# An empty pass of TensorE through its loop over the items, and the alpha*h products moved behind the first gather, in a two-layer decoder with grouped experts

**Trace summary.** The page is one execution under the profiler, slowest core; times in us unless marked ns, Lnnn a source line. Parts: engine busy times, 40 slices in busy tenths (PEclk is TensorE's granted clock), DMA queues, the critical chain, the costliest instruction groups (busy, mean ns, idle before and its releaser), DMA issues.

```text
span 1347.7 us, 17071 instructions
## 1 busy us (share of the span) xinstructions
PE 1113.3 (83%) x6068; PEld 563.5 (42%) x6069; DVE 318.5 (24%) x803; ACT 182.2 (14%) x373; POOL 4.6 (0%) x12
## 2 busy tenths in 40 slices
PE   7999977799977768679799995999998966677775
PEld 5676533344433323224577653444443332223232
DVE  0444541011111111112354463001111111111113
ACT  2223310010001000001223330100001000000100
POOL 0000000000000000000000000000000000000000
PEclk9999988899988889889799997999999988888888
DMA  9913349899999999999931431766989999999994
GB/s 362 376 56 148 143 167 426 341 426 427 430 428 429 429 428 428 429 428 424 419 142 63 178 138 55 270 238 223 426 314 387 428 428 429 428 428 428 429 429 200
DMA packets 34712, 444.84 MB, mean 330 GB/s; under 512 B 4080, under 2 KB 4336, under 8 KB 5872
## 3 DMA queue, kind: packets, MB, share of 16 engines
q1 hardware_dynamic: 33520, 440.10, 78.8%
q0 software_dynamic: 1152, 4.19, 0.9%
HBM read 443.23 MB, written 1.05 MB: 330 GB/s over the span
## 4 chain that ended last, share of the span: by engine, by line
PE 59%; DMA 32%; issue 5%; DVE 3%; SPq 1%; ACT 0%; DVEq 0%; ACTq 0%
DMA ring<-in_w_up_dram 17%; DMA ring<-in_w_down_dram 14%; PE lo L573 11%; PE lo L677 9%; PE lo L561 9%; PE acc L462 8%; PE acc L440 5%; PE lo L548 4%; PE acc L536 3%; PE acc L629 1%; PE lo L536 1%; PE acc L514 1%; PE lo L502 1%; PE acc L736 1%; PE lo L491 1%
## 5 line engine op out<-in xcount | busy, mean ns | idle before, releaser
L573 PE MATMUL lo<-ring,work 128*32 128x512 f32 x2112 | 276.3, 672 | 150.5 <-DMA ring<-in_w_up_dram 131.5
L573 PEld LDWEIGHTS lo<-ring,work 128*32 128x32 f32 x2112 | 68.0, 121 | 339.3 <-issue 164.7
L561 PE MATMUL lo<-ring,work 128*64 128x512 f32 x672 | 152.8, 610 | 26.4 <-issue 23.5
L548 PEld LDWEIGHTS lo<-work,h 128*128 128x128 f32 x1088 | 132.0, 195 | 53.2 <-issue 49.7
L548 PE MATMUL lo<-work,h 128*128 128x128 f32 x1088 | 148.5, 287 | 1.9 <-DVE work L1318 1.9
L677 PE MATMUL lo<-ring,work 128*128 128x512 f32 x288 | 126.9, 601 | 14.2 <-issue 14.2
L462 PE MATMUL acc<-actT,ring 128*128 128x256 f32 x512 | 119.2, 388 | 0.0
L462 PEld LDWEIGHTS acc<-actT,ring 128*128 128x128 f32 x512 | 98.4, 195 | 14.9 <-issue 1.6
L561 PEld LDWEIGHTS lo<-ring,work 128*64 128x64 f32 x672 | 48.2, 140 | 125.9 <-issue 116.7
L677 PEld LDWEIGHTS lo<-ring,work 128*128 128x128 f32 x288 | 55.2, 193 | 83.3 <-issue 83.3
L1383 DVE TENSOR_TENSOR work<-lo,work 64x512 f32<-64x512 f32 x22 | 15.0, 683 | 289.4 <-ACT work L1038 289.4
(11 more groups left out here) (195 smaller groups left out, 679.0 us busy)
## 6 DMA issues: line engine op xcount, KB each, us to landing
ring<-in_w_gate_dram SPq DMA_DIRECT2D x64, 2048.0 KB, 12.9
ring<-in_w_up_dram SPq DMA_DIRECT2D x64, 2048.0 KB, 18.6
ring<-in_w_down_dram SPq DMA_DIRECT2D x64, 2048.0 KB, 24.0
ring<-in_w_in_dram SPq DMA_DIRECT2D x24, 1024.0 KB, 25.1
ring<-in_w_out_dram SPq DMA_DIRECT2D x8, 1024.0 KB, 28.9
ln_gb<-in_ln_dram POOLq DMA_DIRECT2D x8, 512.0 KB, 8.0
cst<-in_consts_dram SPq DMA_DIRECT2D x1, 1544.0 KB, 18.4
h<-in_x_dram SPq DMA_DIRECT2D x1, 1024.0 KB, 5.2
```

What stands on the lines that cost most here:

```text
L548: mm = nc.tensor.matmul(lo[:, 2 + k // 4, (k % 4) * P:(k % 4 + 1) * P], h[:, t, k * P:(k + 1) * P], place_t[:, t], start=(k % 4 == 0 and t ...
L561: mm = nc.tensor.matmul(lo[half * W:(half + 1) * W, bank, :], lhsT, ring[:, s, at:at + 512], start=start, stop=stop, skip_group_check=True)
L573: return nc.tensor.matmul(lo[at * T:(at + 1) * T, bank, :], lhsT, ring[:, s, col:col + 512], start=start, stop=stop, skip_group_check=True)
```

**Old kernel.**

- time, median of 3 runs (lowest to highest): 1347.12 us (1346.08 to 1347.77)
- the profiled execution: its own time, its span: 1349.4 us, 1347.7 us
- TensorE matmul busy: 1113.3 us, 83% of the span
- VectorE busy, ScalarE busy: 318.5 us (24%), 182.2 us (14%)
- bytes moved, mean rate: 444.84 MB, 330 GB/s
- chain that ended last, by what: PE 59%, DMA 32%, issue 5%, DVE 3%
- weight slots' transfers on the chain: `in_w_up` 17%, `in_w_down` 14%
- layer 1: alpha\*h products; ranks begin: 804.51 us for 3.68 us; 810.69 us

**Computes.**

```python
def grouped_moe(h, w_router, b_router, w_gate, w_up, w_down):
    logits = (xt @ w_router).astype(jnp.float32) + b_router.astype(jnp.float32)
    probs = jax.nn.softmax(logits, axis=-1)
    ...   # the best group of four experts by its two highest, then the top two experts in it
    def expert_block(args):
        xblk, e = args
        a = jax.nn.silu(xblk @ w_gate[e]) * (xblk @ w_up[e])
        return a @ w_down[e]
    ...   # every token's two results, weighted by their gates, are added up

def reference(x, ...):
    h = x
    for l in range(DEPTH):
        y = hybrid_mixer(h, w_in[l], b_forget[l], g_dil[l], g_fox[l], w_out[l])
        h = layer_norm(DEEPNORM_ALPHA * h + y, ln1_g[l], ln1_b[l])
        y = grouped_moe(h, w_router, b_router, w_gate[l], w_up[l], w_down[l])
        h = layer_norm(DEEPNORM_ALPHA * h + y, ln2_g[l], ln2_b[l])
    return h
```

**Change tried.** TensorE's loop over the items is put into a loop of two rounds, `real` = 0 and 1. Round 0 runs the item loop once, over an entry of the list whose kind is 4 (`NO_KIND`): it goes through the branches, and no path does any work. Round 1 first does what stood ahead of the loop (ranks, counts, gather), with the alpha\*h products now behind the gather, and then runs the real items. The lists get an entry in front for the empty round and are filled at the kernel's start; the other engines read at shifted places. The wait for the gathered tokens stands inside each path. The diff, cut to its core:

```diff
+NO_KIND = 4
...
-        n_i = sb("n_i", [P, DEPTH], I32)
-        expert_i = sb("expert_i", [P, DEPTH * ITEMS], I32)
-        kind_i = sb("kind_i", [P, DEPTH * ITEMS], I32)
+        n_i = sb("n_i", [P, 2 * DEPTH], I32)
+        expert_i = sb("expert_i", [P, DEPTH * ITEMS + 1], I32)
+        kind_i = sb("kind_i", [P, DEPTH * ITEMS + 1], I32)
...
                 logits(1, range(KB))
-                for t in range(TB):
-                    pe.wait_ge(h_ready, 4 * l + 3 + t)
-                    seed(t)
-
-                pe.wait_ge(sel_ready, l + 1)
-                both = sel[:].rearrange("p t e -> p (t e)")
...
-                mm.then_inc(counts_done, 1)
                 turn0 = pe.snap(start + l + 1)
-                pe.wait_ge(place_ready, turn0)
-                gather(range(KB))
-                pe.wait_ge(plan_ready, l + 2)
-                n = pe.value_load(n_i[0:1, bass.ds(l, 1)], min_val=NEXP, max_val=MOST)
-                with pe.Fori(0, n) as j:
-                    g = pe.snap(start + j)
...
-                    pe.wait_ge(xg_ready, turn)
-                    with pe.If(kind < 1):
...
+                with pe.Fori(0, 2) as real:
+                    with pe.If(real > 0):
+                        pe.wait_ge(sel_ready, l + 1)
+                        both = sel[:].rearrange("p t e -> p (t e)")
...
+                        mm.then_inc(counts_done, 1)
+                        pe.wait_ge(place_ready, turn0)
+                        gather(range(KB))
+                        for t in range(TB):
+                            pe.wait_ge(h_ready, 4 * l + 3 + t)
+                            seed(t)
+
+                        pe.wait_ge(plan_ready, l + 2)
+                        pe.sem_inc(passed, 1)
+                    n = pe.value_load(n_i[0:1, bass.ds(2 * l + real, 1)], min_val=1, max_val=MOST)
+                    with pe.Fori(0, n) as j:
+                        g = pe.snap(start + j)
+                        turn = pe.snap(turn0 + j)
+                        at = pe.snap(real * (l * ITEMS + j + 1))
+                        expert = pe.value_load(expert_i[0:1, bass.ds(at, 1)], min_val=0, max_val=NEXP - 1)
+                        kind = pe.value_load(kind_i[0:1, bass.ds(at, 1)], min_val=0, max_val=NO_KIND)
...
+                        with pe.If(kind < 1):
+                            pe.wait_ge(xg_ready, turn)
...
                         with pe.Else():
-                            tiny_gate_up(ODD, odd_full, full)
-                        tiny_item(full, g, turn)
...
+                            last = pe.value_load(last_i[0:1, bass.ds(at, 1)], min_val=0, max_val=1)
+                            with pe.If(kind < 2):
+                                pe.wait_ge(xg_ready, turn)
...
                             with pe.Else():
...
+                                with pe.If(kind < NO_KIND):
+                                    pe.wait_ge(xg_ready, turn)
+                                    with pe.If(last > 0):
...
+            nc.vector.memset(n_i[:], 1)
+            nc.vector.memset(expert_i[:], 0)
+            nc.vector.memset(odd_i[:], 0)
+            nc.vector.memset(last_i[:], 0)
+            nc.vector.memset(kind_i[:], NO_KIND)
             nc.vector.memset(itab[:], 0.0).then_inc(plan_ready, 1)
```

More of the change, by code:

```diff
@@ L218, in build @@
         start_i = sb("start_i", [P, DEPTH + 1], I32)
-        n_i = sb("n_i", [P, DEPTH], I32)
-        expert_i = sb("expert_i", [P, DEPTH * ITEMS], I32)
-        kind_i = sb("kind_i", [P, DEPTH * ITEMS], I32)
+        n_i = sb("n_i", [P, 2 * DEPTH], I32)
+        expert_i = sb("expert_i", [P, DEPTH * ITEMS + 1], I32)
+        kind_i = sb("kind_i", [P, DEPTH * ITEMS + 1], I32)
         odd_i = sb("odd_i", [P, NEXP], I32)
-        last_i = sb("last_i", [P, DEPTH * ITEMS], I32)
+        last_i = sb("last_i", [P, DEPTH * ITEMS + 1], I32)
         v_tok = work[:, 0:2048].rearrange("p (t c) -> p t c", t=TB)
@@ L866, in _ @@
                 logits(1, range(KB))
-                for t in range(TB):
-                    pe.wait_ge(h_ready, 4 * l + 3 + t)
-                    seed(t)
-                pe.wait_ge(sel_ready, l + 1)
-                both = sel[:].rearrange("p t e -> p (t e)")
-                nc.tensor.matmul(lo[:, 0, 0:2 * NEXP], tri0[:, 0:P], both, start=True, stop=False, skip_group_check=True)
-                nc.tensor.matmul(lo[:, 0, NEXP:2 * NEXP], ones, sel[:, 0, :], start=False, stop=True,
-                                 skip_group_check=True).then_inc(ranks_done, 1)
@@ L876, in _ @@
-                for t in range(TB):
-                    mm = nc.tensor.matmul(lo[:, 1, 0:NEXP], ones, sel[:, t, :], start=(t == 0), stop=(t == 1),
-                                          skip_group_check=True)
-                mm.then_inc(counts_done, 1)
-                turn0 = pe.snap(start + l + 1)
-                pe.wait_ge(place_ready, turn0)
-                gather(range(KB))
-                pe.wait_ge(plan_ready, l + 2)
-                n = pe.value_load(n_i[0:1, bass.ds(l, 1)], min_val=NEXP, max_val=MOST)
@@ L885, in _ @@
-                with pe.Fori(0, n) as j:
-                    g = pe.snap(start + j)
[L887 to L893, removed]
-                    pe.wait_ge(xg_ready, turn)
-                    with pe.If(kind < 1):
-                        with pe.If(odd < 1):
-                            tiny_gate_up(EVEN, even_full, full)
-                        with pe.Else():
-                            tiny_gate_up(ODD, odd_full, full)
-                        tiny_item(full, g, turn)
[L901 to L905, removed]
-                            with pe.Else():
[L907 to L921, removed]
@@ new lines, in _ @@
+                turn0 = pe.snap(start + l + 1)
+                with pe.Fori(0, 2) as real:
+                    with pe.If(real > 0):
+                        pe.wait_ge(sel_ready, l + 1)
+                        both = sel[:].rearrange("p t e -> p (t e)")
+                        nc.tensor.matmul(lo[:, 0, 0:2 * NEXP], tri0[:, 0:P], both, start=True, stop=False, skip_group_check=True)
+                        nc.tensor.matmul(lo[:, 0, NEXP:2 * NEXP], ones, sel[:, 0, :], start=False, stop=True,
+                                         skip_group_check=True).then_inc(ranks_done, 1)
+                        for t in range(TB):
+                            mm = nc.tensor.matmul(lo[:, 1, 0:NEXP], ones, sel[:, t, :], start=(t == 0), stop=(t == 1),
+                                                  skip_group_check=True)
+                        mm.then_inc(counts_done, 1)
+                        pe.wait_ge(place_ready, turn0)
+                        gather(range(KB))
+                        for t in range(TB):
+                            pe.wait_ge(h_ready, 4 * l + 3 + t)
[9 more added lines that the diff above has]
+                        kind = pe.value_load(kind_i[0:1, bass.ds(at, 1)], min_val=0, max_val=NO_KIND)
+                        odd = pe.value_load(odd_i[0:1, bass.ds(expert, 1)], min_val=0, max_val=1)
+                        full = pe.snap(l * (16 * TURNS) + expert * 16 + 32)
+                        even_full = pe.snap(l * (16 * GATE_TURNS) + expert * 8 + 32)
+                        odd_full = pe.snap(l * (16 * GATE_TURNS) + expert * 8 + 24)
+                        with pe.If(kind < 1):
+                            pe.wait_ge(xg_ready, turn)
+                            with pe.If(odd < 1):
+                                tiny_gate_up(EVEN, even_full, full)
+                            with pe.Else():
+                                tiny_gate_up(ODD, odd_full, full)
+                            tiny_item(full, g, turn)
+                        with pe.Else():
+                            last = pe.value_load(last_i[0:1, bass.ds(at, 1)], min_val=0, max_val=1)
+                            with pe.If(kind < 2):
+                                pe.wait_ge(xg_ready, turn)
+                                with pe.If(odd < 1):
+                                    narrow_gate(EVEN, even_full, full)
+                                with pe.Else():
+                                    narrow_gate(ODD, odd_full, full)
+                                narrow_item(full, g, turn)
+                            with pe.Else():
+                                with pe.If(kind < NO_KIND):
+                                    pe.wait_ge(xg_ready, turn)
+                                    with pe.If(last > 0):
+                                        with pe.If(odd < 1):
+                                            wide_gate(True, EVEN, even_full, full)
+                                        with pe.Else():
+                                            wide_gate(True, ODD, odd_full, full)
+                                        wide_item(True, full, g, turn)
+                                    with pe.Else():
+                                        with pe.If(odd < 1):
+                                            wide_gate(False, EVEN, even_full, full)
```

(15 more changed lines are left out.)

**Estimate beforehand.** TensorE, behind at the head of each expert stage, was taken to bound the kernel, as the weight stream waits for its ring slots. Gains of 11 us less 5 for the pass made 6 us: 1341 us, between 1331 and 1352.

**Effect.** The edit cost 0.55% of the run time.

The kernel became slower: 1354.0 us (median of 5 runs, 1353.77 to 1355.66) against 1347.12 us, a ratio of 1.0055 with a 95% interval of 1.004 to 1.0069. (The recorded ratios differ slightly from the quotients of the medians, here 1.0051.) The profiled execution took 1353.77 us, its span is 1352.1 us, 4.4 us over that of before.

What follows compares the result with a forecast made beforehand.

Steps and rivals of the forecast that it cites:

- the 8 to 9 allowed for: Ahead of the ranks, each layer: the empty pass fills a 6.2 us stretch and overruns it by 2 to 3 us.
- a gain of 11 us: Both expert stages, before the pass is charged: about 5 us from layer 0 and about 6 us from layer 1.
- a cost of 5: Ahead of the ranks: the empty pass delays them, 2 to 3 us taken off a layer, 5 us in all.
- The idle times before the items are loading of code: TensorE's item loop: surplus idle before first-met paths (3.99, 8.17, 7.55, 9.78 us; 1.65 when met again) is code loading.
- The pass jumps to three places not yet loaded: Empty pass, between 167.38 and 173.56 us: may not finish in 6.2 us and then delays the ranks, 2 to 3 us a layer.
- Layer 0 gains about 5 us: Layer 0: first item gains nothing, two later stalls shrink; the weight stream's idle 18% of 30 us comes back.
- Layer 1 gains about 6 us: Layer 1's first item: stall gives 8.1 us, products take back about 3, a warmer clock returns 1.
- The way to a slower kernel: Loaded code doesn't stay or doesn't reach the products' code: stalls stay, 3.6 us overrun, products add about 3 a layer; 1360 us.
- Moving the products: Behind the gather, partly in the wait for the plan: alpha*h products (5.38 us, 3.68 in layer 1) fill layer 0's 3.99 us.

**Why the prediction was wrong.**

The main cause: the empty pass lasts 16 us, not the 8 to 9 allowed for (the 6.2 us of its stretch and 2 to 3 more), where TensorE had only 6 us to spare: with the products moved and no pass it waited 6.01 us there for the chosen experts. The pass holds up the ranks by 9.77 us in layer 0 and 10.19 us in layer 1. With ranks held up by 18.1 us in all and nothing else changed the kernel took 20.1 us more. The code that the pass loads ahead and the filled wait give back about 13 of the 20 us, an estimate that takes the delay at one for one; the rest is the measured loss of 6.9 us, 1354.0 against 1347.12 us. The forecast had a gain of 11 us and a cost of 5: what it had wrong was the cost, 5 us against 20.

The long branches of the kernel before, by source line (count, then shortest, median and longest duration in ns, first and last start), with the record that follows two of them, around the second and the third item of layer 0 and at the first item of layer 1:

```profile
L895 PEldq COMPARE_BRANCH  x2: 257/3399/6541, 202.8 to 212.4; - x2
L885 PEldq ALU_OP  x1: 32/32/32, 209.4 to 209.4; - x1
...
L903 PEldq COMPARE_BRANCH  x2: 80/3088/6097, 240.8 to 251.0; - x2
L885 PEldq ALU_OP  x1: 32/32/32, 247.0 to 247.0; - x1
...
L895 PEldq COMPARE_BRANCH  x1: 3513/3513/3513, 821.8 to 821.8; - x1
L903 PEldq COMPARE_BRANCH  x1: 2282/2282/2282, 826.2 to 826.2; - x1
```

Point by point:

- *The idle times before the items are loading of code, and the empty pass takes them out of the item loop.* Right for the long ones, though in layer 0 the code loaded is not that of a new path. In the kernel before, a branch of 6.54 us makes the surplus of the second item's 8.17 us and one of 6.10 us that of the third's 7.55. Both stand at the end of a path, where the line of an `If` (L895 for the tiny kind, L903 for the narrow) also records the jump out of its body, and the loop's counter (L885) comes straight after them, at 209.4 and 247.0 us: they are the jumps from the first tiny and the first narrow item to the end of the loop. In layer 1 the two long branches are the tests themselves, on the way to a wide item. Wrong for the 3.99 us before the first item of layer 0: its branch took 0.10 us, and the time went to four register loads and what surrounds them, from 181.5 to 185.0 us. The three long ones fell from 8.17, 7.55 and 9.78 us to 1.69, 1.55 and 2.62. After the whole pass the loaded code stays: the branch at the head of an item takes 4.40 us in the pass and at most 0.23 us in the items of layer 0 after it, the jumps out of their paths too.
- *The pass jumps to three places not yet loaded, as the first item of layer 1 did in 9.78 us; in 6.2 us it may not be done; 2 to 3 us a layer come off.* This is the step that failed. The three jumps were counted rightly, but priced with two: in the kernel before, the first item of layer 1 makes two long branches (3.51 and 2.28 us; the other 4 of its 9.78 us are registers and short branches), the pass three (4.40, 2.67 and 4.82 us in layer 0). The third, to the end of the loop, is the longest, and it was not in the 9.78 us; the trace of the kernel before had a price for it, the 6.54 us above. Its 4.82 us and the 1.3 us by which the other two are longer bring 9.78 to 15.9 us; measured, 15.75 us pass between logits and ranks in layer 0 and 16.16 us in layer 1. With the empty kind sent straight to the end of the loop, one long branch instead of three, this gap was 7.20 and 7.13 us, which ties the excess to the other two branches and the register load between them. But then the items loaded code again, and no gain over the change as made is shown (ratio to the kernel before 1.0052, with an interval of 1.0027 to 1.0076, against 1.0055).
- *Layer 0 gains about 5 us, by the weight stream's idle time between 252 and 282 us.* The gap closed (share 0.82 to 1.00), but the first transfer that TensorE releases was issued at 200.18 us instead of 192.24. By the rates of the stretches 182 to 262 and 262 to 300 us the stream moved 42.1 MB where it had moved 42.3 (323 GB/s x 80 us + 429 x 38 against 329 x 80 + 421 x 38). In the traces layer 1 begins at 644.45 us, before at 644.43: overrun and gain cancel, so in these two executions the gain was near 10 us, about twice the forecast. TensorE came to be 9 us ahead on the narrow items and then waited for weights.
- *Layer 1 gains about 6 us before the pass is counted.* Right in its terms: the stall gives back 7.2 us (8.1 were forecast), the products take 3.6 (3), and the first wide item's gate and up products take 27.74 instead of 29.75 us on the chain, as the clock is no longer low at their start (2, where 1 was forecast). That is 5.6 us; the 10.19 us of the pass turn it into a loss of 4.6, and between the two traces layer 1 loses 4.4.
- *The way to a slower kernel: what the pass loads does not stay, and it overruns by 3.6 us.* Half of it. The overrun came, nearly three times as long; after the whole pass the code stayed. With the empty kind sent straight to the end of the loop it did not all stay: the first tiny item's jump to the end of the loop took 5.92 us although the pass had been there, and why stays open.
- *Moving the products.* Alone it changed nothing: 1346.37 against 1346.54 us. With the pass it matters: the pass with the products where they had been took 1363.26 us. A term on each side is missing in the forecast for layer 0: with no products just ahead of it the gather took 6.42 us instead of 3.84 (granted clock 0.57 instead of 1.00), and the first item's products, now behind the moved ones, 7.07 us instead of 10.03.

Medians differ by 6.9 us, the traces by 4.4. The traced execution of before took 1349.4 us, 2.3 over its median, which is most of the difference; where in the kernel those 2 us lie no trace shows.

**What to carry to other kernels.**

An idle stretch takes loading of code for nothing only as far as the walk through the code fits in it: count every taken branch of the dry run, the jump to the end of the loop too, and price each from the long branches in the trace (2.2 to 5.1 us here ahead of the items, 5.9 to 6.5 under the full weight stream) before setting them against the stretch. Idle time that no engine ends can be looked up at the branch instructions: a record of microseconds instead of a fifth of one says what it is, and the instruction after it says where the branch went. And what is put ahead of the critical chain is free only up to the wait that it fills, here 6 us.

**What the runs showed of the hardware.**

- A branch to code that is not loaded took TensorE 2.2 to 5.1 us ahead of the items and 5.9 to 6.5 us under a full weight stream, over all runs. The jump to the end of the loop alone: 4.82 us in the changed kernel with a DMA share of 0.05, 6.54 and 6.10 us in the kernel before with a share of 1.00. The first branch of the pass took 4.40 us while the last weights came in (share 0.92). Loaded, the same branches take 0.07 to 0.26 us.
- The Trainium skill, Runtime: NRT & Kernel Launch, section Instruction fetch mechanics, says that a taken branch to a target outside the current window of two pages forces a fetch before the engine goes on. The trace agrees with the stall: five instruction packets of 16 KB (27 make 0.44 MB on the page of the profile) fall into the pass. It does not agree with a window of two for TensorE: after the pass the queue that brought them moves no packet between 185 and 600 us, while the head of the loop, its tiny and narrow paths and its end run one after another. How much stays no run tells: with the empty kind sent straight to the end of the loop, the first tiny item's jump there took 5.92 us at 199.4 us, 28 us after the pass.
- The Trainium skill, Advanced Engine Details and Errata, section Control Flow Timing, gives about 108 ns for a compare-and-branch. The trace has 80 to 233 ns for the loaded branch at the head of an item, with a median of 169.
- The sequencer runs ahead of the matmuls: with the products put behind the gather, the idle time of 5.92 us before the first item (2 us of it the wait for the plan, the rest mostly register loads) became 0.21 us with no pass at all, and the first item's products, which had run at a granted clock of 0.68 (between 185 and 195 us, after that idle time), ran at 1.00 (between 186 and 193 us), the higher of the two levels.
